# Differential scores: products over 128 contraction rows in place of 32

### Which function is being tuned?

```python
DIFF_HEADS = 4
DIFF_QK = 32
DIFF_SCALE = DIFF_QK ** -0.5

def differential_attention(q, k, v, lam):
    s = jnp.einsum('bqhmd,bkhmd->bhmqk', q, k).astype(jnp.float32) * DIFF_SCALE
    p = jax.nn.softmax(s, axis=-1)
    w = p[:, :, 0] - lam * p[:, :, 1]
    return jnp.einsum('bhqk,bkhd->bqhd', w.astype(v.dtype), v)
```

### Which lines change?

The product for a differential score set contracts over all 128 partitions of `dq_wide[:, g, :]` and `dk2[:, g // 4, :]`. `dq_wide` (8 sets of [128, 128], in the arena from 36 KB) holds the queries of set g in their own 32 partitions and zeros in the other 96. POOL makes it by two tensor-tensor products, each 128 x 512 elements, between the memset of the states and the loop over the steps: `dq` broadcast over 4 sets, times a 0/1 pattern `strip` of 4 columns (partition // 32 == column), which comes with the `cols` input. The first differential score waits for `s_init` at 3. Number, size and order of all products on PE stay.

```diff
-               ("kvg", 1), ("sg", 1), ("alog", 8), ("dt", 8), ("lam", 128), ("halo", NHALO), ("df", NOTH),
+               ("kvg", 1), ("sg", 1), ("alog", 8), ("dt", 8), ("lam", 128), ("strip", 4), ("halo", NHALO), ("df", NOTH),
...
+        dq_wide = view(36, 2 * H, P)
...
-                rows = slice(32 * (g % 4), 32 * (g % 4) + 32)
                 if st == H:
                     pe.wait_ge(sm["dk_in"], 16)
+                    pe.wait_ge(sm["s_init"], 3)
...
-                        last = mm(ps[:, 2 + s // SEG, 0:w], dq[rows, g // 4, :], dk2[rows, g // 4, s:s + w],
+                        last = mm(ps[:, 2 + s // SEG, 0:w], dq_wide[:, g, :], dk2[:, g // 4, s:s + w],
                                   start=True, stop=True)
...
             G.memset(view(0, 2 * H * P), 0.0).then_inc(sm["s_init"], 1)
+            for i in range(2):
+
+                G.tensor_tensor(dq_wide[:, 4 * i:4 * i + 4, :], dq[:, i, :].unsqueeze(1).broadcast_to([P, 4, P]),
+                                col("strip", 0, 4).unsqueeze(2).broadcast_to([P, 4, P]), ALU.mult
+                                ).then_inc(sm["s_init"], 1)
             pool.wait_ge(sm["s_init"], 1)
             for m, (c, st, lane) in enumerate(STEPS):
...
-        spread(diff_lambda[0])], axis=1)
+        spread(diff_lambda[0]), (np.arange(P)[:, None] // 32 == np.arange(4)[None, :]).astype(np.float32)], axis=1)
```

### Where does the old version spend its time?

How to read it: one execution, slowest core, us unless ns; L and a number is a source line. 1 busy time by engine, 2 the same in 40 slices (tenths; PEclk the granted TensorE clock), 3 DMA queues, 4 the chain that set the end, 5 groups by cost and what they waited for, 6 DMA issues and landing times. The chain is left out here.

```text
span 753.1 us, 8121 instructions; the slowest of 8 cores (731.2 to 753.1 us)
## 1 busy us (share of the span) xinstructions
PE 664.6 (88%) x3324; PEld 462.0 (61%) x3324; DVE 378.3 (50%) x569; ACT 191.0 (25%) x327; POOL 188.3 (25%) x146
## 2 busy tenths in 40 slices
PE   0789999999999998979997599993899899999986
PEld 0524555555646654644556499993899668567772
DVE  0812004100215537536447979989788754454462
ACT  3523004000102355443425500012000333122230
POOL 0000012210000213112000756645886722111200
PEclk9998999999999999999999879997799999565599
DMA  8998311111461101101000000000000021420000
GB/s 259 339 328 270 84 57 56 55 32 32 134 195 57 56 25 31 57 1 29 0 1 0 16 1 1 1 2 0 1 1 2 0 84 71 154 84 1 0 1 28
DMA packets 9731, 47.87 MB, mean 64 GB/s; under 512 B 1088, under 2 KB 1472, under 8 KB 8288
## 3 DMA queue, kind: packets, MB, share of 16 engines
q1 hardware_dynamic: 9696, 47.37, 19.6%
HBM read 44.22 MB, written 3.15 MB: 63 GB/s over the span
## 5 line engine op out<-in xcount | busy, mean ns | idle before, releaser
L635 PE MATMUL ps<-arena 128*128 128x512 f32 (+4 forms) x992 | 291.2, 450 | 3.5 <-DVE arena L1372 2.1
L635 PEld LDWEIGHTS ps<-arena 128*128 128x128 f32 x992 | 165.9, 193 | 122.2 <-issue 109.5
L1563 DVE SCALAR_TENSOR_TENSOR arena<-arena,cols 128x1312 f32<-128x1312 f32 (+1 forms) x48 | 66.5, 1385 | 1.7
L1922 POOL TENSOR_TENSOR arena<-arena 128x512 f32<-128x512 f32 x42 | 57.1, 1373 | 35.2 <-DVE arena L1683 29.0
L834 PE MATMUL ps<-arena 128*128 128x128 f32 x336 | 45.9, 297 | 1.8 <-POOL arena L1922 1.8
L834 PEld LDWEIGHTS ps<-arena 128*128 128x128 f32 x336 | 43.8, 212 | 3.3 <-POOL arena L1922 3.3
L851 PE MATMUL ps<-arena 128*128 128x128 f32 x336 | 44.2, 275 | 0.0
L844 PE MATMUL ps<-arena 128*128 128x128 f32 x312 | 42.1, 278 | 0.0
L851 PEld LDWEIGHTS ps<-arena 128*128 128x128 f32 x336 | 40.7, 192 | 0.2 <-DVE arena L1676 0.2
L844 PEld LDWEIGHTS ps<-arena 128*128 128x128 f32 x312 | 37.9, 192 | 0.8 <-DVE arena L1676 0.7
L1440 DVE TENSOR_TENSOR arena<-ps,arena 128x512 f32<-128x512 f32 (+1 forms) x6 | 3.3, 557 | 69.5 <-PE ps L711 69.5
(11 more groups left out here) (244 smaller groups left out, 911.4 us busy)
## 6 DMA issues: line engine op xcount, KB each, us to landing
arena<-in_w_in SPq DMA_DIRECT2D x30, 512.0 KB, 3.7
arena<-in_ada_w SPq DMA_DIRECT2D x6, 2048.0 KB, 23.4
arena<-in_x SPq DMA_DIRECT2D x9, 512.0 KB, 9.6
arena<-in_w_out SPq DMA_DIRECT2D x8, 512.0 KB, 5.7
dk_spill<-arena SPq DMA_DIRECT2D x1, 1280.0 KB, 10.1
dv_spill<-arena SPq DMA_DIRECT2D x1, 1280.0 KB, 13.3
arena<-dk_spill SPq DMA_DIRECT2D x1, 1280.0 KB, 6.3
arena<-dv_spill SPq DMA_DIRECT2D x1, 1280.0 KB, 7.9
```

Source lines behind the costliest of these rows:

```text
L635: last = nc.tensor.matmul(ps[:, 3 * parity + bank, at:at + w], w_ring[:, i % W_RING, k * P:(k + 1) * P], hT[:, k, s:s + w], start=(k == 0) ...
L1563: op = V.scalar_tensor_tensor(out=dst[:, 0:n], in0=src[:, j:j + n], scalar=wj, in1=dst[:, 0:n], op0=ALU.mult, op1=ALU.add)
L1922: G.tensor_tensor(b["M"], b["P"], mask, ALU.mult).then_inc(sm["m_done"], 1)
```

### How fast was the old version?

| | us |
|---|---|
| median of 3 runs | 753.13 (751.8 to 753.49) |
| span of the profiled execution, slowest core (core 2) | 753.1 |
| spans of the 8 cores in it | 731.2 to 753.1 |
| PE busy | 664.6 (88%) |
| DVE busy | 378.3 (50%) |
| ACT busy | 191.0 (25%) |
| POOL busy | 188.3 (25%) |

### What did the forecast say?

PE, busy 88% of the span, was taken to bound the kernel, its clock falling under 32-row scores. Core 1's terms, 641.72 + 1.0 + 16.7 + 25.85 + 45.63, gave 730.9, so about 731 us, range 726 to 738.

### Faster or slower?

The edit saved 3.0% of the run time.

The changed kernel takes 731.54 us (median of 4 runs, 730.75 to 732.12) where the kernel before takes 753.31 (median of 4 runs, 751.80 to 755.27). The ratio is 0.970, with an interval of 0.967 to 0.973. The forecast was 731 us. In many later executions of both kernels some cores began the last stage about 20 us late, for a reason ahead of it (core 4 of a repeat of the change at 603.0 us, core 3 beside it at 583.0), which makes their whole times longer and leaves the stage itself to be compared.

The account below looks back on a forecast made before the run.

Parts of the forecast that it names:

- Rows as the cause: Last stage: 32-row differential scores count as less activity, so the clock falls though PE is busy; 128 rows hold it.
- the clock follows busy time: Rival: rows not the cause, only POOL's cost is left, 754.1 us; chance 0.05, or 0.07 with POOL dearer.
- The sum: Core 1's first-score start, POOL's cost and the later score intervals to the end, added up: 730.9 us.
- projection to first score, with POOL: Start of last stage: two POOL products add 2.08 us, 1.06 covered, so the second lane's T is 1.0 us later.
- second to third: Between these differential scores on core 1: 5.44 us in place of 6.35, with the score at 2.41.
- third to fourth: Between these differential scores on core 1: 5.6 us at the full clock in place of 9.37.
- fourth to eighth: Between these differential scores on core 1: 25.85 us, measured at the full clock and taken as unchanged.
- the late fall: Clock fall in core 1's last round, kept in its 45.63 us from eighth score to end; 43.97 without it.
- row price: Cost of 128 rows per differential score: no change from 2.41 us, bounds 0.1 us either way, 0.8 at most.
- wait rival: Rival: idleness between second and third scores brings a clock fall, at worst 4.7 us, 735.6 us; chance 0.13.
- Falls follow the idle piece after the second score: Named sign of being wrong: clock falls after PE's 2.05 us of idleness between second and third scores.
- Around the span: Outside the profiled span: nothing to add, as span 753.1 and median of the runs 753.13 agree.

Follow-up runs that it names:

- GpSimd work alone: Changed kernel with scores reading `dq` over 32 rows again, `dq_wide` made but not read: median 769.29 us, last stage 161.8 to 163.7 us.
- half wide: Changed kernel with only the first four differential scores over 128 rows, the last four over 32: fastest of four executions 746.87 us.
- zero keys: Changed kernel with all differential keys scaled to zero when copied out of the projection: fastest of five executions 730.75 us.
- 64-row scores: Changed kernel with each differential score contracting over 64 rows in place of 128: fastest of six executions 737.63 us.
- run with the wait filled: Changed kernel with ten unread products on PE between second and third differential scores: fastest execution 751.58 us, last stage 144.0 to 145.8 us.
- GpSimd work late: Changed kernel with both POOL products moved behind the state products of the first four steps: fastest execution 742.90 us, last stage 142.4 to 142.6 us.

### Why was the prediction right, and where it was not?

**Rows as the cause: right, and now shown.** The falls come back with the 32-row products alone (GpSimd work alone), only from the score on that is narrow (half wide), and not with zeros in the rows (zero keys). The prediction read this from PE being busy while the clock fell. Of its two witnesses only core 2 was clean: on core 1 the fall begins after 648 us, behind a microsecond from 645 us on in which PE worked 0.21 us. Its rival, that the clock follows busy time, is out: with the GpSimd work alone, PE was busy 2.00 us of 2 on both sides of the fall. The section "Part 1: The HAM clock gate" of "TensorE: Matmul & The Clock Gate" in the Trainium skill says that activity releases the throttle. These runs agree if activity is not read as busy time alone: with PE busy 2.00 us of 2, the clock fell to 0.50 under 32 rows (GpSimd work alone, from 644 us) and held 1.00 under 128 (core 3 of the change, under the first score, 642 to 644 us).

**The sum.** The span came out at 729.8 us, the sum at 730.9. By terms, on the slowest core:

| term | forecast | measured (core 3) |
|---|---|---|
| start of the value projection | 584.50 (core 1) | 583.06 |
| projection to first score, with POOL | 57.2 + 1.0 | 58.7 |
| first to second | 5.68 | 5.55 |
| second to third | 5.44 | 5.34 |
| third to fourth | 5.6 | 6.76 |
| fourth to eighth | 25.85 | 24.84 |
| eighth to end, with the late fall | 45.63 | 45.57 |

From the first score on, the sum of the forecast is 88.2 and that of the trace 88.1, but two terms missed and nearly cancel.

- *The row price was too small a bound.* I took no change, with 0.1 us for each score either way, 0.8 at the most. Fourth to eighth fell by 1.01 us, 0.25 on average for each of four, and the first two intervals by 0.1 each: 1.2 in all. The weight loads behind the score, and its own, tell why. Weight loads, core 4 before and core 6 after, first load behind a score that starts at 661.39 and 648.01:

```profile
663.73 0.97 PEld L873 LDWEIGHTS ps<-arena 128*128 128x128 f32 x8 [0.33 <-issue]
```

```profile
649.94 1.08 PEld L875 LDWEIGHTS ps<-arena 128*128 128x128 f32 x8
```

  Before, the load waits 0.33 us and starts 2.34 us after the score; after, it starts 1.93 us after it, while the score still runs (to 2.31). The wide score's own weights are also loaded 0.11 us ahead of it (from 647.90 us), where the narrow score starts together with its load (661.38). The 64-row scores behave as the 32-row ones (25.9 us, 2.41), so this is apart from the clock.
- *The wait rival came true beside the forecast.* I gave it 0.13 as something that happens in its place. "Falls follow the idle piece after the second score" was also one of the two signs that I had named of being wrong, and on this step the forecast was wrong: it took third to fourth at the full clock. The idle piece was forecast at 2.05 us and measured at 2.14; the fall followed on 7 of 8 cores, with a price of 6.76 - 5.59 = 1.17 us on most (1.70 on core 5), far from the 4.7 that I had taken from a fall under narrow scores. What I held against it, wide products right before and after, did not keep the clock. The run with the wait filled shows that the fall needs the wait. It should have been a term of the sum, at the size of the fall after a wait in the earlier trace rows.
- *POOL: right mechanism, size 1.57 in place of 1.0.* POOL after the change, core 3 (answers to the earlier trace rows):

```profile
591.38 2.04 POOL L1940 TENSOR_TENSOR arena<-arena,cols 128x512 f32<-128x512 f32 x2
593.38 1.26 POOL L1956 TENSOR_TENSOR arena<-arena,const 128x512 f32<-128x512 f32 x1
594.60 1.49 POOL L1962 TENSOR_TENSOR arena<-arena,gates 128x512 f32<-128x512 f32 x1
...
596.05 1.71 POOL L1956 TENSOR_TENSOR arena<-arena,const 128x512 f32<-128x512 f32 x1
```

  The two products take 2.04 us, against 2.08 forecast. But the first Sg behind them (line 1962) moves beside DVE's line 1729, which reads two tiles of the arena, and takes 1.49 in place of 1.04. 2.04 + 0.45 - 1.06 = 1.43 us is about what PE then waits (1.33 in the trace). The start of the stage grows by 1.46; set against the GpSimd work late, which has the same wide scores, the price is 1.57 (58.69 against 57.12), as the wide first score comes 0.1 us earlier and hides that much. I had let the queue shift with fixed durations.
- *The late fall* was kept on the slowest core, and cores 1 to 4 have it (45.6 us from the eighth score to the end); the other four do not (44.0 to 44.2).
- *Around the span.* I took nothing, from a span and a median that agreed by chance. All four runs of the change lie 1.9 us above their longest core (731.67 against 729.8), so a sum of 730.9 for the span stood for about 732.8. The slowest core began the stage 1.4 us earlier than assumed (583.06 against 584.50), and that hid it. Core 6 began later still, at 583.78, but is not the slowest, as it has neither fall.

So the direction, the cause and the size of the gain were right; that 731.0 met 731.54 so closely is in part the cancelling of these terms.

### What carries over to other kernels?

When the clock falls while PE is busy, look at how many rows the products use, not only at gaps: a product over 32 rows may be padded with zeros to 128 at the same length, and held the clock here while PE was busy. After such a gain PE outruns what feeds it, so look next for the longest wait that opens in the same stage and put work from elsewhere into it. Added work on a queue with little cover should go where that queue idles, and its neighbours should be priced at what they take beside the other engines in the new place.

### What was not expected of the hardware?

- Rows counted whatever they held: with all-zero keys the clock held at 1.00 under the scores as with real ones.
- A wait of 2.14 us was followed by half clock on 7 and on 8 of 8 cores in two executions of the same kernel (and on 8 with zero keys), and on none when the first score came 1.0 or 1.6 us earlier in the stage, each in one profiled execution. All cores of an execution behaved nearly alike.
- Behind a score over 32 or 64 rows the next weight load starts late (2.34 us after the score's start), and the score's own load does not start ahead of it; between fourth and eighth this costs 0.25 us on average for each score at the full clock. Over 96 rows (the latent scores, 2.31 us) and 128 the next load starts 1.93 to 1.94 us after the score.
- The same POOL products took 1.04 us (line 1962) and 1.26 (line 1956) alone or beside DVE products that read PSUM (lines 1759 and 1742), and 1.49 and 1.71 when they started beside a running DVE product that reads two tiles of the arena (line 1729). DVE lost too: line 1729 took 1.69 us in place of 0.69 when it started 0.11 us behind one of them.
